# Gate and up of a mixture-of-experts kernel: seven half-size products for eight, with sums on VectorE and glu on GpSimd

## The chip, the cores and the metric

One core of a Trainium2 chip runs the kernel. The metric is the device time of one execution in microseconds (us), lower is better. All data are float32.

## The reference, cut to what matters

A block of a streaming encoder: attention and state-space heads, a mixture of experts, a gated embedding, for 1024 tokens of 1024 numbers. The change is in the experts. Each token goes to 4 of 32 experts; an expert multiplies its rows by a 1024 x 2048 matrix (gate and up), clamps, and multiplies by a 1024 x 1024 matrix (down):

```python
def clamped_swiglu(gu):
    gate = jnp.minimum(gu[:, :D_FF], SWIGLU_LIMIT)
    up = jnp.clip(gu[:, D_FF:], -SWIGLU_LIMIT, SWIGLU_LIMIT)
    return gate * jax.nn.sigmoid(SWIGLU_ALPHA * gate) * (up + 1.0)
...
        act = clamped_swiglu(xb @ w_gu[e] + b_gu[e])
        return act @ w_dn[e] + b_dn[e]
```

## The kernel before, in words

The rows of each expert are cut into passes of one of twelve widths (`WIDTHS`, L51). All passes of a width stand together, in the order of `WIDTHS`; each width is a loop (`Fori`) on every engine with a count known only at run time. With these inputs there are 33 passes: 4 over 96 rows, 5 over 108, 3 over 112, 5 over 120, 2 over 128, 1 over 232, 2 over 64, 1 over 200, 2 over 192, 1 over 168, 4 over 144, 3 over 136. "Wide" means over 128 rows (12 passes).

A pass, on each engine:
- **SyncE** loads the next expert's weights: eight chunks of gate and up, 1 MB each (`gu_chunk`, each as soon as TensorE is through with chunk f of this pass), then four of down.
- **TensorE** (`expert_pass`, L1987) goes through f = 0 to 7. For each f it makes gate and up of 128 columns: for each of the two, eight products over k into half of PSUM bank f % 2. In passes up to 128 rows each product is two, of 64 weight columns each (L1999), in wide ones it is one of 128 (L1996). It waits for chunk f, and for the bank to be free (`gu_evac`, two f behind). Then come the down products (L2014; L2027 for 96 and 64 rows) into banks 2 to 5, each f as soon as `act_ready` says that its column is there.
- **VectorE** (`wide_pass`, L1485) copies the bias (L1488, L1489), and for each f adds it and clamps (L1504, L1505, out of PSUM), waits for ScalarE's sigmoid, and multiplies (L1494, L1497). After f = 7 it transposes the rows of the next pass, which GpSimd gathered (L1478, two of 1024 elements), and then, when the down products are done, transposes the output for passes of the "turned" kinds (L1517, L1519): 108 to 128 rows and all wide ones.
- **ScalarE** makes the sigmoid (L925), f after f; it copies the output of 96- and 64-row passes (L911).
- **GpSimd** (`serve_pass`, L683) loads the bias of the next expert (L688), gathers the rows of the pass after next with indirect DMAs (L642) once the transposes are done, stores the output with four DMAs when it is ready (L695, L699), waits until these stores have landed (L705), and only then goes on to the next pass.

After the last pass the projections of the embedding (L2058) stand ahead of the gathers of all output rows (L720), the final gate (L2074) and the norms. Ahead of the passes lies the rest of the block, some 589 us.

## Time and profile before

| what | us |
|---|---|
| median of 3 runs | 2144.84 |
| fastest, slowest run | 2142.67, 2151.13 |
| the profiled execution | 2144.75 |
| its span on the core | 2143.2 |

The profile is of one execution. A group of instructions has one row: line, engine, operation, tiles, shape and count, then busy time of all, mean duration of one, and the idle time of the engine ahead of them with what ended it. A float32 product is two MATMUL records with two loads of weights, so a pair of 64-column products is four MATMUL records. "issue" means that nothing in the profile released the instruction. PE is TensorE, DVE VectorE, ACT ScalarE, POOL GpSimd, SP SyncE.

### The profile page before, as it was taken

To read this page: it belongs to the slowest core of one execution; us is meant where nothing else is said; L and a number is where in the kernel's file an instruction comes from. 1 tells how busy PE (TensorE), PEld (TensorE's weight loads), DVE (VectorE), ACT (ScalarE), POOL (GpSimd) and SP (SyncE) were. 2 spreads that over 40 slices of the span, in tenths; PEclk is the share of its full clock that TensorE was granted. 3 is DMA by queue.
4 is the path that set the end of the run, shared out by engine and by line. 5 is a ranking of instruction groups with operands and counts; after the bars stand their busy time and mean duration, and the time that the engine had idled before them with its cause. 6 is when DMAs were issued, how large, how long until landed. Compare 5 with 4: busy or idle time off the path is not lost.

```text
span 2143.2 us, 56799 instructions
## 1 busy us (share of the span) xinstructions
PE 2101.0 (98%) x23506; PEld 1747.5 (82%) x23506; DVE 1000.6 (47%) x2164; ACT 369.4 (17%) x768; POOL 600.5 (28%) x905
## 2 busy tenths in 40 slices
PE   9999999999799999999999999999999999999998
PEld 7545566544488999999999999899999999999443
DVE  4665467534644545454444442442223433343574
ACT  3120166501411101010000000010000000000444
POOL 0466678300123131313122120132112222222420
PEclk9999999999999999999999999999999999999999
DMA  5100011512399999999999985797667888885741
GB/s 213 46 19 13 6 61 39 194 53 75 108 410 416 418 416 420 412 375 366 351 348 348 338 332 206 287 412 269 231 228 262 299 313 303 306 315 199 256 157 40
DMA packets 101821, 528.25 MB, mean 246 GB/s; under 512 B 22328, under 2 KB 26216, under 8 KB 49616
## 3 DMA queue, kind: packets, MB, share of 16 engines
q1 hardware_dynamic: 76896, 465.58, 57.4%
q0 software_dynamic: 24816, 61.12, 8.3%
q8 instruction: 80, 1.31, 0.2%
q14 instruction: 29, 0.24, 0.0%
HBM read 496.06 MB, written 27.30 MB: 244 GB/s over the span
## 4 chain that ended last, share of the span: by engine, by line
PE 91%; DVE 3%; issue 2%; ACT 2%; DMA 1%; POOL 1%; POOLq 0%; DVEq 0%; SPq 0%; ACTq 0%
PE ps L1999 23%; PE ps L1996 20%; PE ps L2014 19%; PE ps L1703 5%; PE ps L2074 3%; PE ps L2027 3%; PE ps L1808 3%; PE ps L1692 3%; PE ps L1815 2%; PE ps L1722 1%; PE ps L1654 1%; PE ps L1788 1%; PE ps L1756 1%; PE ps L1687 1%; DVE x L1537 1%
## 5 line engine op out<-in xcount | busy, mean ns | idle before, releaser
L1999 PE MATMUL ps<-xT,wg 128*64 128x108 f32 (+5 forms) x10752 | 504.0, 256 | 9.4 <-issue 6.2
L1999 PEld LDWEIGHTS ps<-xT,wg 128*64 128x64 f32 x10752 | 500.4, 138 | 13.1 <-issue 13.1
L1996 PE MATMUL ps<-xT,wg 128*128 128x144 f32 (+5 forms) x3072 | 429.7, 303 | 0.0
L1996 PEld LDWEIGHTS ps<-xT,wg 128*128 128x128 f32 x3072 | 426.6, 190 | 2.0 <-issue 0.6
L2014 PE MATMUL ps<-actT,wd 128*64 128x108 f32 (+9 forms) x5376 | 410.7, 274 | 0.4 <-issue 0.4
L2014 PEld LDWEIGHTS ps<-actT,wd 128*64 128x64 f32 (+1 forms) x5376 | 406.5, 152 | 1.4 <-issue 0.6
L1504 DVE TENSOR_SCALAR gb<-ps,bcur 128x256 f32<-128x256 f32 x264 | 127.8, 484 | 470.8 <-PE ps L1996 245.7
L925 ACT ACTIVATE sg<-gb 128x256 f32<-128x256 f32 x264 | 110.1, 417 | 1209.8 <-DVE gb L1504 1209.8
L642 POOL DMA_INDIRECT xg<-normalised_rows,rowc x184 | 178.3, 969 | 74.0 <-issue 45.7
L672 POOL COPY rowc<-rowq 128x8 uint32 (+1 forms) x34 | 6.4, 189 | 581.8 <-DVE xT L1478 579.4
L1517 DVE STREAM_TRANSPOSE yb<-ps 128x1024 f32<-128x1024 f32 x27 | 33.7, 1250 | 290.6 <-PE ps L2014 290.6
L1494 DVE TENSOR_TENSOR tb<-gb,sg 128x256 f32<-128x256 f32 x264 | 112.3, 426 | 42.4 <-ACT sg L925 42.4
L1505 DVE TENSOR_SCALAR ub<-ps,bcur 128x256 f32<-128x256 f32 x264 | 125.5, 476 | 0.0
L1497 DVE SCALAR_TENSOR_TENSOR actT<-ub,tb 128x256 f32<-128x256 f32 x264 | 112.2, 425 | 9.1
L2074 PE MATMUL ps<-wpg,xnT 128*128 128x512 f32 x256 | 112.5, 595 | 2.4 <-ACT xnT L938 2.4
L688 POOL DMA_DIRECT2D bin__191<-in_b_exp x33 | 19.0, 576 | 305.9 <-issue 305.9
L2074 PEld LDWEIGHTS ps<-wpg,xnT 128*128 128x128 f32 x256 | 47.6, 190 | 61.6 <-issue 54.5
L699 POOL DMA_DIRECT2D expert_rows<-yb x108 | 62.3, 578 | 114.7 <-DVE yb L1519 64.5
L1478 DVE STREAM_TRANSPOSE xT<-xg 128x1024 f32<-128x1024 f32 x66 | 78.0, 1220 | 0.0
L1808 PE MATMUL ps<-wout,attnT 128*128 128x512 f32 x128 | 58.1, 597 | 0.0
L1815 PE MATMUL ps<-wout,ssmT 128*128 128x512 f32 x128 | 57.7, 593 | 0.0
L2027 PE MATMUL ps<-wd,actT 128*32 128x256 f32 x1024 | 57.1, 380 | 0.4 <-issue 0.4
(428 smaller groups left out, 1986.9 us busy)
## 6 DMA issues: line engine op xcount, KB each, us to landing
wg<-in_w_gu SPq DMA_DIRECT2D x264, 1024.0 KB, 7.4
wd<-in_w_dn SPq DMA_DIRECT2D x132, 1024.0 KB, 7.7
...
```

The source lines that it names most:

```text
L642: g.indirect_dma_start(xg[:, half, DQ * r:DQ * r + DQ], None, hs[:, :], bass.IndirectOffsetOnAxis(ap=rows[:, r, half:half + 1], axis=0)).t ...
L925: a.activation(sg[:, f % 2, :], gb[:, f % 2, :], ACT.Sigmoid, scale=1.702).then_inc(S("sig_ready"), 1)
L1494: v.tensor_tensor(tb[:, f % 2, :], gb[:, f % 2, :], sg[:, f % 2, :], ALU.mult).then_inc(S("tb_ready"), 1)
L1497: v.scalar_tensor_tensor(actT[:, f, :], ub[:, f % 2, :], -6.0, tb[:, f % 2, :], ALU.max, ALU.mult).then_inc(S("act_ready"), 1)
L1504: v.tensor_scalar(gb[:, f % 2, :], ps[:, f % 2, 0:W], bcur[:, f:f + 1], 7.0, ALU.add, ALU.min).then_inc(S("g_ready"), 1)
L1505: v.tensor_scalar(ub[:, f % 2, :], ps[:, f % 2, W:2 * W], bcur[:, 8 + f:9 + f], 8.0, ALU.add, ALU.min).then_inc(S("gu_evac"), 1)
L1808: ins = m.matmul(ps[:, WO_BANK[w], :], attnT[:, k, t * P:t * P + P], wout[:, k, n * 512:n * 512 + 512], start=(k == 0), stop=(k == 3))
L1996: ins = m.matmul(ps[:, f % 2, g_ * W:g_ * W + w], wg[:, f, k, g_, :], xT[:, k, 0:w], start=(k == 0), stop=(k == KT - 1))
L1999: ins = m.matmul(ps[c:c + 64, f % 2, g_ * W:g_ * W + w], wg[:, f, k, g_, c:c + 64], xT[:, k, 0:w], start=(k == 0), stop=(k == KT - 1))
L2014: ins = m.matmul(ps[c:c + cols, 2 + o_ // 2, W * (o_ % 2):W * (o_ % 2) + w], wd[:, f, P * o_ + c:P * o_ + c + cols], actT[:, f, 0:w], star ...
L2027: ins = m.matmul(ps[GR * j:GR * j + GR, 2 + r // 2, 256 * (r % 2):256 * (r % 2) + 256], actT[:, f, GR * r:GR * r + GR], down_cols(f, j, 1) ...
L2074: ins = m.matmul(ps[:, 2 + n, :], xnT[:, t % 2, k, :], wpg[:, k, n * 512:n * 512 + 512], start=(k == 0), stop=(k == KT - 1))
```

## The change: what it does

Gate and up of a wide pass are written as a product of 2 x 2 blocks: rows (even, odd) by depth (k 0 to 3, 4 to 7), and weights by the same two halves of the depth and gate, up. Strassen's form in Winograd's order takes seven products of a quarter of the size (half the rows, half the depth, gate's or up's columns) in place of eight, and sums ahead of and behind them.
- TensorE: `seven_products` for wide passes, each as pairs of 64 weight columns, into banks f % 2 and 6 + f % 2. From the third product on it waits for sums of weights (`t_first` for f of 0 and 1, `t_rest` for the others). Passes up to 128 rows wait for `t_first` too, ahead of gate and up.
- VectorE: per f four sums of weights of 4 x 128 elements (`weight_sums`, two f ahead; those of f = 0 and 1 of the next pass at the end of a turned pass, behind four sums of rows, `row_sums`), and four operations that put the seven products together (`seven_out`). It no longer clamps or multiplies in wide passes.
- GpSimd: bias, both clamps, the glu (`glu_out`, five operations for each f) in wide passes, at the head of `serve_pass`.
- ScalarE: a copy of the first product to SBUF for each f, ahead of the sigmoid.
- The 64-row passes go last instead of behind the 232-row pass.
- Semaphores of the preparation are merged (`prep_mm`, `prep_evac`, `stat_mm`), and the small tiles `gdT` and `bdn` move to make room.

```diff
 TOPK = 4
 W = 256
 FT = 8
-WIDTHS = (96, 108, 112, 120, 128, 232, 64, 200, 192, 168, 144, 136)
+WIDTHS = (96, 108, 112, 120, 128, 232, 200, 192, 168, 144, 136, 64)
 WMAX = max(WIDTHS)
 SPLITS = -(-T // WMAX)
 GR = 32
+HC = max(WIDTHS) // 2
+SLOT = 120
+STEPS = 2 * FT + 2 * FT + 3
 ND = 4
 DQ = D // ND
...
-        gb = at("gb", [P, 2, W], F32, o); o += 2048
-        ub = at("ub", [P, 2, W], F32, o); o += 2048
-        sg = at("sg", [P, 2, W], F32, o); o += 2048
-        tb = at("tb", [P, 2, W], F32, o); o += 2048
+        quad_b = at("quad_b", [P, 4, 2, W], F32, o); o += 8192
+        gb, ub, sg, tb = (quad_b[:, i] for i in range(4))
         xg = at("xg", [P, 2, D], F32, o); o += 8192
...
-        gdT = at("gdT", [P, 2, P], F32, R_S + 28928)
-        bdn = at("bdn", [P, D], F32, R_S + 24832)
+        gdT = at("gdT", [P, 2, P], F32, sums_at)
+        sx = at("sx", [P, 4, 4, HC], F32, o)
+        tw = at("tw", [P, 2, 4, 4, P], F32, o + 64 * HC)
+        assert o + 64 * HC + 16384 <= R_C
+        bdn = at("bdn", [P, D], F32, par_at)
...
             gather_pass(0, 1)
-            def serve_pass(b, form, blocks):
+            def glu_out(b, f, n):
+                z = f % 2
+                wait_at("gu_evac", b * FT + f + 3)
+                g.tensor_scalar(gb[:, z, 0:n], gb[:, z, 0:n], bcur[:, f:f + 1], 7.0, ALU.add, ALU.min).then_inc(S("g_ready"), 1)
+                g.tensor_scalar(ub[:, z, 0:n], ub[:, z, 0:n], bcur[:, 8 + f:9 + f], 8.0, ALU.add, ALU.min).then_inc(S("u_step"), 1)
+                wait_at("u_step", b * 2 * FT + 2 * f + 1)
+                g.tensor_scalar(ub[:, z, 0:n], ub[:, z, 0:n], -6.0, 1.0, ALU.max, ALU.mult)
+                wait_at("sig_ready", b * FT + f + 1)
+                g.tensor_tensor(tb[:, z, 0:n], gb[:, z, 0:n], sg[:, z, 0:n], ALU.mult).then_inc(S("u_step"), 1)
+                wait_at("u_step", b * 2 * FT + 2 * f + 2)
+                g.tensor_tensor(actT[:, f, 0:n], ub[:, z, 0:n], tb[:, z, 0:n], ALU.mult).then_inc(S("act_ready"), 1)
+            def serve_pass(b, form, blocks, n):
+                if n > P:
+                    wait_at("be_ld", b * 16 + 16)
+                    wait_at("act_ready", b * FT)
+                    g.tensor_copy(bcur[:, 0:8], bin_[:, 0:8])
+                    g.tensor_scalar(bcur[:, 8:16], bin_[:, 8:16], 1.0, 1.0, ALU.add, ALU.mult).then_inc(S("be_used"), 1)
+                else:
+                    pool.sem_inc(S("u_step"), 2 * FT)
                 e = pool.value_load(passrow[0:1, bass.ds(4 * b + 4, 1)], min_val=0, max_val=E - 1)
                 r0 = pool.value_load(passrow[0:1, bass.ds(4 * b + 1, 1)], min_val=0, max_val=ROWS)
                 wait_at("be_used", b + 1)
                 pool.dma_start(bin_[:, :], b_exp[bass.ds(e, 1)].rearrange("o p c -> (o p) c")).then_inc(S("be_ld"), 16)
+                if n > P:
+                    for f in range(FT):
+                        glu_out(b, f, n)
                 wait_at("rows1_ld", b * 64 + 64)
                 gather_pass(b, 2)
             for (form, blocks), c in runs_of(store_kind):
                 begin, end = end, pool.value_load(endi[0:1, c:c + 1], min_val=c + 1, max_val=MAXPASS)
                 with pool.Fori(begin, end) as b:
-                    serve_pass(b, form, blocks)
+                    serve_pass(b, form, blocks, max(w for w in WIDTHS if store_kind(w) == (form, blocks)))
             wait_at("be_ld", npass * 16 + 16)
             wait_at("rows0_ld", npass * 64 + 128)
             wait_at("rows1_ld", npass * 64 + 64)
...
             for c, w in enumerate(WIDTHS):
                 begin, end = end, act.value_load(endi[0:1, c:c + 1], min_val=c + 1, max_val=MAXPASS)
                 with act.Fori(begin, end) as b:
+                    if w <= P:
+                        act.sem_inc(S("p1_out"), FT)
                     for f in range(FT):
+                        if w > P:
+                            act.wait_ge(S("p1_mm"), b * FT + f + 1)
+                            if f >= 2:
+                                act.wait_ge(S("act_ready"), b * FT + f - 1)
+                            a.activation(sg[:, f % 2, 1:w:2], ps[:, 6 + f % 2, 0:w // 2], ACT.Copy).then_inc(S("p1_out"), 1)
                         act.wait_ge(S("g_ready"), b * FT + f + 1)
                         a.activation(sg[:, f % 2, :], gb[:, f % 2, :], ACT.Sigmoid, scale=1.702).then_inc(S("sig_ready"), 1)
...
+            steps = [0]
+            def step(b, ins):
+                steps[0] += 1
+                ins.then_inc(S("v_step"), 1)
+                dve.wait_ge(S("v_step"), b * STEPS + steps[0])
             v.memset(ones[:, :], 1.0).then_inc(S("ones_ready"), 1)
...
+            dve.sem_inc(S("t_first"), 1)
             dve.wait_ge(S("rows0_ld"), 64)
             v.transpose(xT[:, :, 0:GR * NGR].rearrange("p c (r j) -> p r c j", r=NGR),
                         xg[:, 0, 0:DQ * NGR].rearrange("p (r c i) -> p r c i", r=NGR, i=32)).then_inc(S("xt_evac"), 1)
-            def wide_pass(b, blocks=0):
+            def weight_sums(b, z, f):
+                b11, b12 = wg[:, f, 0:4, 0, :], wg[:, f, 0:4, 1, :]
+                b21, b22 = wg[:, f, 4:8, 0, :], wg[:, f, 4:8, 1, :]
+                t_ = lambda i: tw[:, z, i]
+                step(b, v.tensor_tensor(t_(0), b12, b11, ALU.subtract))
+                v.tensor_tensor(t_(2), b22, b12, ALU.subtract)
+                step(b, v.tensor_tensor(t_(1), b22, t_(0), ALU.subtract))
+                return v.tensor_tensor(t_(3), t_(1), b21, ALU.subtract)
+            def row_sums(b):
+                a11, a12 = xT[:, 0:4, 0:2 * HC:2], xT[:, 4:8, 0:2 * HC:2]
+                a21, a22 = xT[:, 0:4, 1:2 * HC:2], xT[:, 4:8, 1:2 * HC:2]
+                s_ = lambda i: sx[:, i]
+                step(b, v.tensor_tensor(s_(0), a21, a22, ALU.add))
+                v.tensor_tensor(s_(2), a11, a21, ALU.subtract)
+                step(b, v.tensor_tensor(s_(1), s_(0), a11, ALU.subtract))
+                return v.tensor_tensor(s_(3), a12, s_(1), ALU.subtract)
+            def seven_out(b, f, h):
+                z = f % 2
+                dve.wait_ge(S("gu_mm"), b * FT + f + 1)
+                if f >= 2:
+                    dve.wait_ge(S("act_ready"), b * FT + f - 1)
+                lo = ps[:, z, 0:4 * SLOT].rearrange("p (s t) -> p s t", t=SLOT)[:, :, 0:h]
+                hi = ps[:, 6 + z, 0:3 * SLOT].rearrange("p (s t) -> p s t", t=SLOT)[:, :, 0:h]
+                pair = tb[:, z, 0:2 * SLOT].rearrange("p (s t) -> p s t", t=SLOT)[:, :, 0:h]
+                u2, p1 = sg[:, z, 0:2 * h:2], sg[:, z, 1:2 * h:2]
+                dve.wait_ge(S("p1_out"), b * FT + f + 1)
+                step(b, v.tensor_tensor(quad_b[:, 0:4:2, z, 0:2 * h:2], hi[:, 1:3], p1.unsqueeze(1).to_broadcast([P, 2, h]), ALU.add))
+                step(b, v.tensor_tensor(pair, lo[:, 1:3], u2.unsqueeze(1).to_broadcast([P, 2, h]), ALU.add))
+                v.tensor_tensor(ub[:, z, 0:2 * h].rearrange("p (t s) -> p s t", s=2), pair, lo[:, 0:2], ALU.add)
+                v.tensor_tensor(gb[:, z, 1:2 * h:2], pair[:, 1], lo[:, 3], ALU.subtract).then_inc(S("gu_evac"), 1)
+            def rows_out(b, blocks):
+                dve.wait_ge(S("y_free"), b + 1)
+                dve.wait_ge(S("dn_mm"), b * 4 + 4)
+                yt = yb[:, :, :].rearrange("p h (c o i) -> p (h c) o i", c=4, i=32)
+                yp = ps[:, 2:6, :].rearrange("p k (z c i) -> p c (k z) i", z=2, i=32)
+                ins = v.transpose(yt[:, 0:4], yp[:, 0:4])
+                if blocks > 4:
+                    ins = v.transpose(yt[:, 4:blocks], yp[:, 4:blocks])
+                ins.then_inc(S("y_evac"), 1)
+            def rows_and_sums(b):
+                dve.wait_ge(S("rows0_ld"), b * 64 + 128)
+                dve.wait_ge(S("rows1_ld"), b * 64 + 64)
+                turn_in(0)
+                step(b, turn_in(1))
+                row_sums(b).then_inc(S("xt_evac"), 1)
+                for f in range(2):
...
+                    dve.wait_ge(S(f"in_ld{f}"), b * 16 + 64)
+                    ins = weight_sums(b, f, f)
+                ins.then_inc(S("t_first"), 1)
+            def seven_pass(b, blocks, h):
+                steps[0] = 0
+                for f in range(FT):
+                    seven_out(b, f, h)
+                    if f + 2 < FT:
+                        dve.wait_ge(S(f"in_ld{f + 2}"), b * 16 + 48)
+                        weight_sums(b, f % 2, f + 2).then_inc(S("t_rest"), 1)
+                rows_and_sums(b)
+                assert steps[0] == STEPS
+                rows_out(b, blocks)
+            def wide_pass(b, blocks=0, late=False):
+                if late:
+                    dve.wait_ge(S("act_ready"), b * FT)
+                dve.sem_inc(S("t_rest"), FT - 2)
+                steps[0] = 0
                 dve.wait_ge(S("be_ld"), b * 16 + 16)
                 v.tensor_copy(bcur[:, 0:8], bin_[:, 0:8])
                 v.tensor_scalar(bcur[:, 8:16], bin_[:, 8:16], 1.0, None, ALU.add).then_inc(S("be_used"), 1)
...
                     glu_out(f)
+                if blocks:
+                    rows_and_sums(b)
+                    dve.sem_inc(S("v_step"), STEPS - steps[0])
+                    rows_out(b, blocks)
+                    return
                 dve.wait_ge(S("rows0_ld"), b * 64 + 128)
                 dve.wait_ge(S("rows1_ld"), b * 64 + 64)
                 turn_in(0)
                 turn_in(1).then_inc(S("xt_evac"), 1)
-                if blocks:
-                    dve.wait_ge(S("y_free"), b + 1)
-                    dve.wait_ge(S("dn_mm"), b * 4 + 4)
-                    yt = yb[:, :, :].rearrange("p h (c o i) -> p (h c) o i", c=4, i=32)
-                    yp = ps[:, 2:6, :].rearrange("p k (z c i) -> p c (k z) i", z=2, i=32)
-                    ins = v.transpose(yt[:, 0:4], yp[:, 0:4])
-                    if blocks > 4:
-                        ins = v.transpose(yt[:, 4:blocks], yp[:, 4:blocks])
-                    ins.then_inc(S("y_evac"), 1)
+                dve.sem_inc(S("t_first"), 1)
+                dve.sem_inc(S("v_step"), STEPS - steps[0])
             end = 0
             for blocks, c in runs_of(turn_kind):
                 begin, end = end, dve.value_load(endi[0:1, c:c + 1], min_val=c + 1, max_val=MAXPASS)
                 with dve.Fori(begin, end) as b:
-                    wide_pass(b, blocks)
+                    if blocks > 4:
+                        seven_pass(b, blocks, max(w for w in WIDTHS if turn_kind(w) == blocks) // 2)
+                    else:
+                        wide_pass(b, blocks, end is not begin and c == NW - 1)
                 if c == runs_of(turn_kind)[0][1]:
                     link(v.tensor_tensor(smap[:, :, :], smap[:, :, :], stt[:, :].unsqueeze(1).to_broadcast([P, 8, 32]), ALU.add))
                     link(v.tensor_tensor(oh[:, :, :, :], oh[:, :, :, :], smap[:, :, :].unsqueeze(2).to_broadcast([P, 8, TOPK, 32]), ALU.mult))
...
+            def seven_products(b, f, h):
+                z = f % 2
+                even, odd = slice(0, 2 * h, 2), slice(1, 2 * h, 2)
+                a11, a12, a22 = xT[:, 0:4, even], xT[:, 4:8, even], xT[:, 4:8, odd]
+                b11, b21, b22 = wg[:, f, 0:4, 0], wg[:, f, 4:8, 0], wg[:, f, 4:8, 1]
+                for i, (bank, slot, rows, weights) in enumerate((
+                        (6 + z, 0, a11, b11), (6 + z, 1, a12, b21), (6 + z, 2, sx[:, 1, :, 0:h], tw[:, z, 1]),
+                        (z, 0, sx[:, 3, :, 0:h], b22), (z, 1, sx[:, 0, :, 0:h], tw[:, z, 0]), (z, 2, sx[:, 2, :, 0:h], tw[:, z, 2]), (z, 3, a22, tw[:, z, 3]))):
+                    if i == 3:
+                        ins.then_inc(S("p1_mm"), 1)
+                    if i == 2:
+                        if f < 2:
+                            pe.wait_ge(S("t_first"), b + 1)
+                        else:
+                            pe.wait_ge(S("t_rest"), b * (FT - 2) + f - 1)
+                    for k in range(4):
+                        for c in (0, 64):
+                            ins = m.matmul(ps[c:c + 64, bank, SLOT * slot:SLOT * slot + h], weights[:, k, c:c + 64], rows[:, k],
+                                           start=(k == 0), stop=(k == 3), skip_group_check=True)
+                ins.then_inc(S("gu_mm"), 1)
             def expert_pass(b, w):
                 pe.wait_ge(S("xt_evac"), b + 1)
+                if w <= P:
+                    pe.wait_ge(S("t_first"), b + 1)
+                    pe.sem_inc(S("p1_mm"), FT)
                 for f in range(FT):
                     pe.wait_ge(S(f"in_ld{f}"), b * 16 + 48)
                     pe.wait_ge(S("gu_evac"), b * FT + f + 1)
+                    if w > P:
+                        seven_products(b, f, w // 2)
+                        continue
                     for g_ in range(2):
                         for k in range(KT):
-                            if w > P:
-                                ins = m.matmul(ps[:, f % 2, g_ * W:g_ * W + w], wg[:, f, k, g_, :], xT[:, k, 0:w], start=(k == 0), stop=(k == KT - 1))
-                            else:
-                                for c in (0, 64):
-                                    ins = m.matmul(ps[c:c + 64, f % 2, g_ * W:g_ * W + w], wg[:, f, k, g_, c:c + 64], xT[:, k, 0:w],
-                                                   start=(k == 0), stop=(k == KT - 1))
+                            for c in (0, 64):
+                                ins = m.matmul(ps[c:c + 64, f % 2, g_ * W:g_ * W + w], wg[:, f, k, g_, c:c + 64], xT[:, k, 0:w],
+                                               start=(k == 0), stop=(k == KT - 1))
                     ins.then_inc(S("gu_mm"), 1)
                 pe.wait_ge(S("y_evac"), b + 1)
```

Left out: the merged semaphores, the places of tiles, and the lines around these parts.

## Rows read from the trace of the kernel before

**Rows 1.** The page: code queue of the DMA engines, and the chain by engine.
```profile
q8 instruction: 80, 1.31, 0.2%
...
PE 91%; DVE 3%; issue 2%; ACT 2%; DMA 1%; POOL 1%; POOLq 0%; DVEq 0%; SPq 0%; ACTq 0%
```

**Rows 2.** TensorE groups, shapes apart: busy us, mean ns | idle before, releaser.
```profile
L1996 PE MATMUL ps<-xT,wg 128*128 128x144 f32 x1024 | 126.1, 286 | 0.0
L1999 PE MATMUL ps<-xT,wg 128*64 128x108 f32 x2560 | 120.0, 256 | 0.0
...
L1996 PE MATMUL ps<-xT,wg 128*128 128x136 f32 x768 | 89.4, 279 | 0.0
...
L1996 PE MATMUL ps<-xT,wg 128*128 128x192 f32 x512 | 83.5, 326 | 0.0
...
L1996 PE MATMUL ps<-xT,wg 128*128 128x232 f32 x256 | 50.4, 360 | 0.0
...
L1996 PE MATMUL ps<-xT,wg 128*128 128x200 f32 x256 | 43.6, 333 | 0.0
...
L1996 PE MATMUL ps<-xT,wg 128*128 128x168 f32 x256 | 36.6, 306 | 0.0
```

**Rows 3.** Timeline of TensorE: start us, us, what, xcount [idle before].
```profile
780.06 12.00 PE L2014 MATMUL ps<-actT,wd 128*64 128x108 f32 x254
...
1372.07 3.94 PE L1999 MATMUL ps<-xT,wg 128*64 128x64 f32 x127 [1.30 <-issue]
1378.07 5.50 PE L1999 MATMUL ps<-xT,wg 128*64 128x64 f32 x127 [2.05 <-issue]
...
1394.58 15.15 PE L1999 MATMUL ps<-xT,wg 128*64 128x64 f32 x512
...
1708.33 31.52 PE L1996 MATMUL ps<-xT,wg 128*128 128x144 f32 x256
```

**Rows 4.** Timeline of GpSimd: output stores of a pass, bias load of the next.
```profile
1300.24 0.57 POOL L688 DMA_DIRECT2D bin__191<-in_b_exp  x1 [5.95 <-issue]
...
1385.00 0.58 POOL L688 DMA_DIRECT2D bin__191<-in_b_exp  x1 [14.14 <-issue]
...
1710.95 2.43 POOL L699 DMA_DIRECT2D expert_rows<-yb  x4 [2.82 <-DVE yb L1519]
1723.46 0.57 POOL L688 DMA_DIRECT2D bin__191<-in_b_exp  x1 [10.09 <-issue]
...
1948.59 0.58 POOL L688 DMA_DIRECT2D bin__191<-in_b_exp  x1 [5.12 <-issue]
```

**Rows 5.** VectorE groups, shapes apart.
```profile
L1494 DVE TENSOR_TENSOR tb<-gb,sg 128x256 f32<-128x256 f32 x264 | 112.3, 426 | 42.4 <-ACT sg L925 42.4
...
L1554 DVE TENSOR_TENSOR sgp<-ple_in,sgp 128x512 f32<-128x512 f32 x16 | 11.1, 693 | 20.1 <-ACT sgp L945 20.1
...
L1130 DVE TENSOR_TENSOR v_i<-phi_i,t 128x512 f32<-128x512 f32 x4 | 7.0, 1754 | 0.0
```

**Rows 6.** GpSimd groups, shapes apart.
```profile
L593 POOL TENSOR_TENSOR gel<-u 128x512 f32<-128x512 f32 x8 | 8.3, 1040 | 0.0
...
L581 POOL TENSOR_TENSOR p<-phi_i,t 128x512 f32<-128x512 f32 x4 | 6.8, 1704 | 44.0 <-DVE t L1126 44.0
...
L629 POOL TENSOR_SCALAR sc<-sc,rden 128x256 f32<-128x256 f32 x8 | 3.7, 480 | 0.6 <-DVE rden L1215 0.6
...
L629 POOL TENSOR_SCALAR sc<-sc,rden 128x128 f32<-128x128 f32 x8 | 2.9, 374 | 11.3 <-DVE rden L1215 11.3
...
L560 POOL TENSOR_TENSOR p<-phi_i,sq_i 128x256 f32<-128x256 f32 x4 | 2.5, 619 | 0.0
```

**Rows 7.** Timeline of VectorE at the end of a 108-row pass.
```profile
782.19 2.36 DVE L1478 STREAM_TRANSPOSE xT<-xg 128x1024 f32<-128x1024 f32 x2
```

**Rows 8.** ScalarE groups, shapes apart.
```profile
L925 ACT ACTIVATE sg<-gb 128x256 f32<-128x256 f32 x264 | 110.1, 417 | 1209.8 <-DVE gb L1504 1209.8
```

**Rows 9.** One stretch: us, PE, PEld, DVE, ACT, POOL busy (x), PEclk, DMA share, GB/s.
```profile
1379.20:1382.60 3.40, 3.40 (x72) 3.40 (x68) 2.21 (x6) 0.71 (x2) 0.00 (x0) 0.50 1.01 422
```

50 lines of the change are left out of this document (26 added, 24 removed).

## The prediction

> **What bounds the kernel now.** I read the page first: TensorE carries 91% of the chain that ended last [rows 1]. Then TensorE's groups with shapes kept apart: the gate and up products of the twelve passes over 128 rows (L1996) are six rows [rows 2], 31.5 us for each 144-row pass, 29.8 at 136, 41.75 at 192, 36.6 at 168, 43.6 at 200, 50.4 at 232; in none of them did TensorE wait. They sum to 429.6 us, and only these can shrink. So the question is what the other engines must now deliver inside them, and when: I read when GpSimd becomes free in a pass [rows 4], and what VectorE and GpSimd instructions take alone and beside each other [rows 5, 6]. In the tail and in the narrow passes TensorE is just as full, so every wait added there is paid.
>
> **The products.** A wide pass has 16 products of 2h columns per f over 128 weight columns; it gets 28 pairs of products of h columns, each pair two 64-column halves side by side. Narrow passes already run in such pairs: 64 columns took 118 ns a pair (15.15 us over 128 pairs) [rows 3], 108 columns 187 ns (120.0 us over 640) [rows 2]. On the line through them h = 68 gives 124 ns, 72: 130, 84: 149, 96: 168, 100: 174, 116: 200. A pass of 224 pairs is then 29.2 us at 144 rows, 27.9 at 136, 33.5 at 168, 37.6 at 192, 39.0 at 200, 44.8 at 232. The saving is small at the small widths, as a short pair costs more than its columns: 4x2.3 + 3x1.9 + 3.1 + 2x4.2 + 4.6 + 5.6 = 36.6 us in all. That is what the change can bring at most.
>
> **GpSimd comes late.** The clamps and glu move from VectorE to GpSimd, whose program for a pass begins only when the output rows of the pass before have landed in HBM. In the second 144-row pass gate and up begin at 1708.33 [rows 3]; GpSimd issues the four output stores from 1710.95, waits 10.09 us for them, and issues the bias load at 1723.46 [rows 4], 15.1 us into the pass, when half of gate and up is done. Until now nothing urgent stood behind that wait. Now the first clamp does, about 1.1 us after that load's issue (0.57 us of it the load itself, the rest the two bias copies, an estimate). Where the wait was 5.95 us (into the 232-row pass) the load comes at some 11 us, where it was 5.12 (into the last 136-row pass) at 10, and behind the 232-row pass, with 14.14 us, at 19.5 [rows 4]; in the new order the 200-row pass stands there.
>
> What queues behind it decides. ScalarE's program is: copy out product one of f=0, sigmoid of f=0, copy of f=1, and so on. The sigmoid waits for GpSimd's first clamp, so the copy of f=1 waits too, so VectorE's sums out of f=1 wait, and TensorE may not start f=3 before these have freed the bank. The sums out of f=1 end at the bias load + 1.1 + a clamp 0.39 (144 elements between the rows of 128 and 256 [rows 6]) + sigmoid 0.42 [rows 8] + copy 0.3 + three hand-offs of 0.1 (VectorE's wait for a sigmoid was 42.4 us over 264 [rows 5]) = load + 2.5, + the sums out themselves, O. O is three operations of 2h elements and one of h: by 426 ns at 256 and 693 at 512 [rows 5], with 0.1 us for own waits, 1.26 us at 144, 1.44 at 192, 1.58 at 232. At 144 rows that is 18.9 us, where TensorE has been through three f since 10.9: it stands still for 8 us.
>
> **VectorE's sums.** For each f it adds four sums of weights, 512 elements from two SBUF tiles each: 4 x 0.69 = 2.77 us alone [rows 5]. But such an operation took 1754 ns where GpSimd's operations ran beside it, and GpSimd's 1704 where it takes 1040 alone [rows 5, 6]; 693 + 1040 = 1733, so the two took turns, each waiting for the other's whole instruction. GpSimd's five operations for an f become ready just when VectorE turns to the weights: three one-input clamps (0.39 us at 144, 0.43 at 192, 0.46 at 232) fall between the four sums, the two products (0.43 to 0.58) beside the next O, which reads PSUM. So S, the sums of weights, is 2.77 + 3x0.39 = 3.93 us at 144 and 136, 4.05 at 192 and 168, 4.15 at 232. Bound from below: no turns, 2.77. I take the turns, since the rows show them operation by operation.
>
> After the sums out of f=1 come S for f=3, then four times O+S (f=4 to 7), then the five products of f=7 that wait for the last sums, R = 5/7 of an f (2.6 us at 144, 2.5 at 136, 3.0, 3.3, 3.5 and 4.0 up to 232). Gate and up: 144 rows 18.9 + 3.9 + 4x5.19 + 2.6 = 46.1 us, 14.6 more than now; 136: 46.0, +16.2 twice, and +11.2 in the last; 168: 47.9, +11.3; 192: 48.2, +6.4 twice; 200: 53.2, +9.6; 232: 15.1 + 4.2 + 22.9 + 4.0 = 46.2, -4.2. **Sum: 58.4 + 32.4 + 11.2 + 11.3 + 12.8 + 9.6 - 4.2 = +131.5 us.** With S at 2.77 the same sum is +64.
>
> **The narrow passes.** VectorE's row sums and the sums of weights of the next f=0 and f=1 are made at the end of every turned pass, and a narrow pass waits for them. After a 108-row pass's gate and up VectorE is through with the transposes 4.5 us into the down products [rows 7, 3]; four row sums of 464 elements (0.64 each) and eight sums of weights add 8.0, so 12.5 us, against 12.0 of down products [rows 3]. Five such passes at +0.6 are +3; the ten wider ones have longer down products and hide it. GpSimd's gathers lie beside these sums; between nothing and one turn each I take nothing.
>
> **The order, the code and the clock.** The two 64-row passes at the end save one transpose, but the last stores there wait longer for GpSimd's gathers, which a 7 us down part doesn't cover: +2 us (0 to 4). Semaphores merged and tiles moved in the preparation cost nothing: no instruction is added before the loops. When a loop is first entered TensorE stood idle 1.30 and 2.05 us after each 127 products and as many loads [rows 3] with no releaser shown; I read it as one packet of code (80 of them, 1.31 MB [rows 1]). A wide loop gets 896 products for gate and up in place of 256; here VectorE's pace leaves time for that code, so 0 (to 3 us in each of six loops). The Trainium skill, "Runtime: NRT & Kernel Launch", section Instruction fetch mechanics, calls crossing such a block mostly hidden; by that the 64-row pass would have had no idle time, which its rows contradict.
> After the 2.05 us of idle time the granted clock was 0.50 for 3.4 us [rows 9], and 127 products took 5.50 us instead of 3.94 [rows 3], 1.56 lost. TensorE will now idle 8 us and then over a microsecond in each f. I take one such loss for eleven passes, +17 us; bounds: nothing, where VectorE is the later anyway, and 40.
>
> In all 131.5 + 3 + 2 + 17 = +153 us. The profiled execution took 2144.75 us with a span of 2143.2; the median of the runs is 2144.84, so no correction. 2144.75 + 153 = **2298 us**.
>
> **Rivals.**
> (1) Sums and clamps don't hinder each other: S = 2.77 and no loss by the clock, +64 + 5 = 2214 us. For it: the clamps read one SBUF tile only, and the turns are seen between operations of other shapes. Against: the 1754 ns.
> (2) The wide loop's code, some 2048 products and loads, outgrows what stays loaded; the largest now is 1536 (108 rows, 512 + 256 products and as many loads), which ran five times without a gap. Then every wide pass is paced by code, about 6 us per 127 products (3.94 + 2.05) [rows 3], some 48 us of gate and up: hardly more than VectorE's 46, so +2 to +5 for a pass, 2330 us. The Trainium skill, in the same section of "Runtime: NRT & Kernel Launch", puts TensorE's buffer at 2048 instructions, which speaks for this rival; no run here shows that figure.
> (3) Faster: the store's wait is short, so that GpSimd starts before TensorE ends f=1. It decides at a bias load by 5 us into the pass, with S undisturbed. Then 144 and 136 come out even (O+S = 4.03 us per f against 3.65 of products), and 168 to 232 keep their 21.7 us: 2144.75 - 21.7 + 5 = 2128 us. Against: the shortest of the waits read puts the load at 10 us.
>
> **How the numbers follow.** Forecast 0.58, rival 1 0.17, rival 2 0.13, rival 3 0.06; 0.06 for what lies between rivals 1 and 3. The range takes in the forecast with its bounds, rival 2, and most of rival 1: 2205 to 2345. A measurement of this kernel tells about 0.5% from no change. Faster 0.06, same 0.03, slower 0.91.
>
> **What would show it.** Right: in each wide pass but the 232-row one TensorE idles some 8 us ahead of f=3 on VectorE's sums out; ScalarE's second copy starts just behind its first sigmoid; GpSimd's first clamp stands some 16 us into the pass; VectorE's sums of weights average about 1 us in place of 0.69; gate and up of a 144-row pass take 44 to 48 us. Wrong: an early first clamp, sums at 0.69 us, or TensorE without gaps in the wide passes. Fewer output rows in flight, so that the stores land sooner, would make it milder than I say.

## The result and the profile after

| what | us |
|---|---|
| median after, 4 runs (range) | 2298.98 (2294.41 to 2304.86) |
| median before, 4 runs beside them | 2147.76 |
| ratio, 95% interval | 1.0713 (1.069 to 1.0737) |
| span of the profiled execution | 2293.8 |

The change is 7% slower. Between the two profiled executions the span grew by 150.6 us, and from the start of each pass to the start of the next that is: +136.4 in the twelve wide passes (forecast: 131.5 for waits and 17 for the clock), +0.9 in the 64-row passes, +4.6 in the narrow ones from the second on (forecast 3), +10.0 from the end of the last down product to the end (forecast 2 for the order), -1.3 up to the start of the second pass. The sum came out as the prediction said, and that is luck: two of its terms were wrong by tens of us in opposite directions, as the rows below and the experiments show. The six first passes of a width grew by 78.5 us (the prediction's waits give 53.9 for them), the six later ones by 57.9 (77.6).

Of all runs one, of e4 below, was in the chip's slow state (2947.73 us at a lower granted clock) and is left out of its row.

The page after, queue of code and chain by engine, against [rows 1]:

```profile
q8 instruction: 172, 2.82, 0.5%
...
PE 69%; issue 10%; POOL 9%; DVE 5%; DMA 4%; ACT 2%; POOLq 1%; DVEq 0%; SPq 0%; ACTq 0%
```

TensorE fell from 91% of the chain to 69%. GpSimd and VectorE were expected there; the 10% of "issue" (time that nothing in the profile ended) and twice the packets of code were not.

TensorE in the first 144-row pass and into the second (timeline: start us, us, what, count, idle time before and what ended it), against the 31.52 us without a gap in [rows 3]:

```profile
1649.13 1.27 PE L2126 MATMUL ps<-xT,wg 128*64 128x72 f32 x32
...
1672.41 2.19 PE L2126 MATMUL ps<-xT,wg 128*64 128x72 f32 x32 [11.29 <-DVE quad_b L1565]
...
1686.03 0.72 PE L2126 MATMUL ps<-sx,tw 128*64 128x72 f32 x16 [1.16 <-DVE tw L1539]
...
1698.45 15.95 PE L2160 MATMUL ps<-actT,wd 128*128 128x144 f32 x128
1718.59 1.34 PE L2126 MATMUL ps<-xT,wg 128*64 128x72 f32 x17 [4.18 <-issue]
1722.17 1.10 PE L2126 MATMUL ps<-xT,wg 128*64 128x72 f32 x14 [2.25 <-issue]
```

Two different kinds of gap matter. Ahead of f = 3 (1672.41) TensorE waits 11.29 us for VectorE's sums out, as forecast. At the return of the loop (1718.59) it stands 4.18 us, and 2.25 us again one stretch later, and nothing releases it. All of the six widths' first passes have the first gap (5.1 us at 232 rows, 5.7, 5.6, 5.9, 11.3, and 10.0 at 136). None of the six later passes of a width has it; each of those has the second (2.7 us at 192 rows, 3.8 to 4.2 in the others, and 2.1 to 3.4 us of "issue" inside gate and up). Small waits for sums of weights stand in both, up to 1.3 us in an f (1686.03). Gate and up took 49.4 us in the first 144-row pass and 39.1 to 40.2 in the later three. The granted clock was at its lower level, 0.50 (1.2 of 2.4 GHz), in the 4.41 us behind such a stop (window: us, then PE, PEld, DVE, ACT, POOL busy with counts, PEclk, DMA share, GB/s):

```profile
1718.59:1723.00 4.41, 2.16 (x32) 2.06 (x34) 0.00 (x0) 0.00 (x0) 2.34 (x4) 0.50 0.86 288
```

ScalarE, then GpSimd, in the same first pass (timelines):

```profile
1650.95 0.24 ACT L960 ACTIVATE quad_b<-ps 128x72 f32<-128x72 f32 x1 [13.88 <-PE ps L2126]
1670.59 0.42 ACT L962 ACTIVATE quad_b<-quad_b 128x256 f32<-128x256 f32 x1 [19.39 <-POOL quad_b L694]
1670.91 0.22 ACT L960 ACTIVATE quad_b<-ps 128x72 f32<-128x72 f32 x1
```

```profile
1652.75 2.39 POOL L729 DMA_DIRECT2D expert_rows<-yb  x4
1666.90 0.19 POOL L708 COPY bcur<-bin__188 128x8 f32<-128x8 f32 x1 [11.76 <-issue]
...
1669.08 0.61 POOL L715 DMA_DIRECT2D bin__188<-in_b_exp  x1 [1.81 <-issue]
1669.78 0.78 POOL L694 TENSOR_SCALAR quad_b<-quad_b,bcur 128x144 f32<-128x144 f32 x1
1670.64 0.77 POOL L695 TENSOR_SCALAR quad_b<-quad_b,bcur 128x144 f32<-128x144 f32 x1
1671.61 0.70 POOL L697 TENSOR_SCALAR quad_b<-quad_b 128x144 f32<-128x144 f32 x1 [0.20 <-POOL quad_b L695]
...
1674.90 1.10 POOL L694 TENSOR_SCALAR quad_b<-quad_b,bcur 128x144 f32<-128x144 f32 x1
...
1679.79 1.09 POOL L694 TENSOR_SCALAR quad_b<-quad_b,bcur 128x144 f32<-128x144 f32 x1
```

This is the forecast chain, row by row: stores issued, 11.76 us of waiting until they land, bias copies, bias load 19.95 us into the pass (forecast 15.1), first clamp, sigmoid, and ScalarE's second copy directly behind that sigmoid, 20 us after its first. From then on GpSimd is never idle for long and begins an f every 4.9 us (1674.90 to 1679.79). Its one-input clamps take 0.70 to 0.78 us where none of VectorE's sums runs beside them; the forecast had 0.39.

VectorE's groups after, shapes apart (busy us, mean ns | idle before), against the 693 ns of [rows 5]:

```profile
L1538 DVE TENSOR_TENSOR tw<-wg,tw 128x512 f32<-128x512 f32 x126 | 106.3, 844 | 0.0
L1537 DVE TENSOR_TENSOR tw<-wg 128x512 f32<-128x512 f32 x126 | 101.9, 809 | 4.4
L1539 DVE TENSOR_TENSOR tw<-tw,wg 128x512 f32<-128x512 f32 x126 | 93.0, 738 | 4.4
L1536 DVE TENSOR_TENSOR tw<-wg 128x512 f32<-128x512 f32 x126 | 90.2, 716 | 0.0
...
L1562 DVE TENSOR_TENSOR quad_b<-ps,quad_b 128x144 f32<-128x144 f32 x56 | 17.2, 308 | 128.3 <-ACT quad_b L960 67.8 <-PE ps L2126 60.5
```

The sums of weights are stretched beside GpSimd, but by 0.02 to 0.15 us in the mean and not by a whole clamp each: 0.78 us in the mean of all four, where the prediction had about 1.

### The profile page after: what moved, and what is told of

Same layout as the page of the kernel before. It is cut to its first block, busy times and chain, and to the rows that moved or that the text cites. A ratio compares the mean times of both kernels' runs of the same rounds, so it can differ in the third digit from the quotient of the medians.

```text
span 2293.8 us, 74973 instructions
## 1 busy us (share of the span) xinstructions
PE 2111.1 (92%) x31186; PEld 1742.1 (76%) x31186; DVE 1384.5 (60%) x2752; ACT 383.7 (17%) x864; POOL 1034.8 (45%) x1409
## 4 chain that ended last, share of the span: by engine, by line
PE 69%; issue 10%; POOL 9%; DVE 5%; DMA 4%; ACT 2%; POOLq 1%; DVEq 0%; SPq 0%; ACTq 0%
PE ps L2145 22%; PE ps L2160 16%; PE ps L1824 5%; PE ps L2126 4%; DMA expert_rows<-yb 3%; PE ps L2220 3%; POOL quad_b L694 3%; PE ps L1929 2%; PE ps L1813 2%; PE ps L1936 2%; PE ps L2173 2%; POOL quad_b L699 2%; POOL quad_b L695 2%; PE ps L1843 1%; PE ps L1775 1%
## 5 line engine op out<-in xcount | busy, mean ns | idle before, releaser
L2145 PE MATMUL ps<-xT,wg 128*64 128x108 f32 (+5 forms) x10752 | 499.4, 256 | 14.9 <-issue 11.6
L2145 PEld LDWEIGHTS ps<-xT,wg 128*64 128x64 f32 x10752 | 495.0, 137 | 20.3 <-issue 20.1
L962 ACT ACTIVATE quad_b<-quad_b 128x256 f32<-128x256 f32 x264 | 110.1, 417 | 1126.2 <-DVE quad_b L1624 623.2
L2126 PE MATMUL ps<-sx,tw 128*64 128x72 f32 (+5 forms) x4608 | 215.9, 243 | 46.4 <-DVE tw L1539 40.7
L2126 PEld LDWEIGHTS ps<-sx,tw 128*64 128x64 f32 x4608 | 192.8, 143 | 55.5 <-DVE tw L1539 49.1
L2126 PE MATMUL ps<-xT,wg 128*64 128x72 f32 (+5 forms) x3072 | 146.9, 248 | 80.4 <-DVE quad_b L1565 43.7
L1624 DVE TENSOR_SCALAR quad_b<-ps,bcur 128x256 f32<-128x256 f32 x168 | 81.3, 484 | 230.0 <-PE ps L2145 230.0
L2126 PEld LDWEIGHTS ps<-xT,wg 128*64 128x64 f32 x3072 | 134.8, 145 | 84.3 <-DVE quad_b L1565 44.8
L679 POOL COPY rowc<-rowq 128x8 uint32 (+1 forms) x34 | 10.3, 302 | 312.6 <-DVE sx L1549 241.6
L694 POOL TENSOR_SCALAR quad_b<-quad_b,bcur 128x144 f32<-128x144 f32 (+3 forms) x96 | 106.1, 1105 | 14.2 <-DVE quad_b L1565 5.5
L1538 DVE TENSOR_TENSOR tw<-wg,tw 128x512 f32<-128x512 f32 x126 | 106.3, 844 | 0.0
L1537 DVE TENSOR_TENSOR tw<-wg 128x512 f32<-128x512 f32 x126 | 101.9, 809 | 4.4
L1539 DVE TENSOR_TENSOR tw<-tw,wg 128x512 f32<-128x512 f32 x126 | 93.0, 738 | 4.4
L1536 DVE TENSOR_TENSOR tw<-wg 128x512 f32<-128x512 f32 x126 | 90.2, 716 | 0.0
L695 POOL TENSOR_SCALAR quad_b<-quad_b,bcur 128x144 f32<-128x144 f32 (+3 forms) x96 | 86.2, 898 | 8.7
```

The costliest lines, as they stand in the source:

```text
L694: g.tensor_scalar(gb[:, z, 0:n], gb[:, z, 0:n], bcur[:, f:f + 1], 7.0, ALU.add, ALU.min).then_inc(S("g_ready"), 1)
L695: g.tensor_scalar(ub[:, z, 0:n], ub[:, z, 0:n], bcur[:, 8 + f:9 + f], 8.0, ALU.add, ALU.min).then_inc(S("u_step"), 1)
L962: a.activation(sg[:, f % 2, :], gb[:, f % 2, :], ACT.Sigmoid, scale=1.702).then_inc(S("sig_ready"), 1)
L1537: v.tensor_tensor(t_(2), b22, b12, ALU.subtract)
L1538: step(b, v.tensor_tensor(t_(1), b22, t_(0), ALU.subtract))
L1539: return v.tensor_tensor(t_(3), t_(1), b21, ALU.subtract)
```

## The experiments

Each time is given over the kernel before of the same chip and job ("over before"); the changed kernel itself is 151 us over.

| run | what it is | over before, us | ratio (95%) | code packets |
|---|---|---|---|---|
| e1 | before, 64-row passes last | +11.6 | 1.0046 (1.0028, 1.0063) | 80 |
| e2 | after, stores' wait moved back | +101.1 | 1.0449 (1.0414, 1.0483) | 172 |
| e3 | before, half-size products alone | +52.4 | 1.0228 (1.0197, 1.0258) | 170 |
| e4 | as e3, 128 columns in one | +174.7 | 1.0804 (1.0759, 1.0849) | 89 |
| e5 | as e3, f < 6 | +40.4 | 1.0195 (1.0178, 1.0212) | 147 |
| e6 | e2 without sums of weights | +53.7 | 1.0239 (1.0221, 1.0256) | 172 |
| e7 | e2, clamps as multiplications | +63.2 | 1.0287 (1.0270, 1.0304) | 172 |
| e8 | as e3, f < 4 | -9.3 | 0.9958 (0.9943, 0.9974) | 95 |
| e9 | all mended, seven products for f < 4 | +49.1 | 1.0216 (1.0189, 1.0242) | 104 |
| e10 | after, ScalarE's copy one f ahead | +127.3 | 1.0602 (1.0584, 1.0620) | 172 |

**The order alone (e1).**

```diff
-WIDTHS = (96, 108, 112, 120, 128, 232, 64, 200, 192, 168, 144, 136)
+WIDTHS = (96, 108, 112, 120, 128, 232, 200, 192, 168, 144, 136, 64)
```

> The kernel before with the 64-row passes last, nothing else. My account of the change puts its longer tail (TensorE waits 9.3 us for the first normed rows there, 1.4 before) down to the order: the last pass is so short that GpSimd gathers and stores behind it. Then +8 to +11 us, about 2155 us. Rival: the tail is longer because of the other parts (clock, late GpSimd); then within 3 us of before, and no idle time over 3 us ahead of the first norms.

It cost 11.6 us, where the prediction had 2. The changed kernel's tail shows how (timelines of GpSimd and of TensorE):

```profile
2128.98 2.13 POOL L725 DMA_DIRECT2D expert_rows<-yb  x4
2141.76 1.02 POOL L750 DMA_INDIRECT yg<-expert_rows,slots  x1 [10.65 <-issue]
```

```profile
2161.64 1.94 PE L2211 MATMUL ps<-cst,xn 128*128 128x128 f32 x8 [9.28 <-DVE xn L1669]
```

The last stores go out 5.4 us after the last down product (2123.6), behind the gathers that a 7 us down part doesn't cover; the gathers of the output rows wait 10.65 us for their landing, and the projections that hid this are through 9.28 us too early. In e1 itself these are 11.58 and 10.27 us, in the kernel before 6.30 and 1.36.

**The wait for the stores (e2).**

```diff
-                pool.wait_ge(S("y_st"), b * 64 + 64)        # behind the stores of the pass
-                pool.sem_inc(S("y_free"), 1)
...
                 if n > P:
                     for f in range(FT):
                         glu_out(b, f, n)
+                pool.wait_ge(S("y_st"), b * 64 + 64)
+                pool.sem_inc(S("y_free"), 1)
                 wait_at("rows1_ld", b * 64 + 64)
```

> The changed kernel, but GpSimd waits for the landing of a pass's stores behind the clamps of the next pass instead of ahead of them. If GpSimd's lateness is the main cost, the 5 to 11 us that TensorE waits for VectorE's sums out ahead of f=3 in first passes of a width go, and later passes shorten too: some 50 to 70 us less than the change, 2230 to 2250 us. Rival: the code of the wide loop, fetched again in each pass, paces TensorE: then the idle time moves to issue, and the gain stays under 25 us.

(Four small loads ahead of the loops raise the semaphore to its first value.) The run took 50 us less than the changed kernel. The gap ahead of f = 3 is gone from all first passes (144 rows: 69.5 us to 57.2; 136: 66.5 to 56.0). In the first 144-row pass the bias load comes 8.3 us in, and f = 3 starts without a wait (timelines of GpSimd and of TensorE; the pass starts at 1624.16):

```profile
1632.48 0.61 POOL L717 DMA_DIRECT2D bin__188<-in_b_exp  x1 [1.37 <-issue]
```

```profile
1635.99 1.22 PE L2129 MATMUL ps<-xT,wg 128*64 128x72 f32 x32
1639.01 0.72 PE L2129 MATMUL ps<-sx,tw 128*64 128x72 f32 x16 [1.80 <-DVE tw L1542]
```

The later passes gained nothing (144 rows: 61.8, 61.0, 55.0 against 59.4, 59.2, 56.0), where the expectation had them shorter: the wait had not stood in them. So the late GpSimd was worth 50 us, and something else holds the later passes.

**The products alone (e3).** The kernel before with the 28 pairs straight from rows and weights; sums, putting together and VectorE's new work are left out.

> The kernel before, but TensorE makes in wide passes 28 pairs of half-size products per f in place of 16 products, straight from rows and weights; the sums ahead of them and behind them are left out, VectorE clamps and multiplies as before. Products alone, without any code cost: 2145 - 37 = 2108 us. If the wide loop's code (2048 products and loads) no longer stays loaded: 4 us of idle time without a releaser at each return of a loop, half clock behind it, and gate and up of first passes near 40 us or more; then 2150 to 2200 us, no gain at all.

The products by themselves lose 52 us, where the prediction had them save 36.6. With nothing else changed, the gaps at the returns are there (timeline of TensorE, second and third 144-row pass):

```profile
1695.01 15.95 PE L2021 MATMUL ps<-actT,wd 128*128 128x144 f32 x128
1715.37 1.66 PE L1998 MATMUL ps<-xT,wg 128*64 128x72 f32 x22 [4.41 <-issue]
1719.49 13.82 PE L1998 MATMUL ps<-xT,wg 128*64 128x72 f32 x383 [2.46 <-issue]
...
1771.32 1.70 PE L1998 MATMUL ps<-xT,wg 128*64 128x72 f32 x22 [4.47 <-issue]
```

Nothing in the profile releases TensorE at these gaps, which points to its own instructions: a wide loop now has 2048 products and loads, counted as the records of the profile (8 x 224 for gate and up, 256 for down). The next experiments test that.

**Fewer products and loads in the loop (e4, e5, e8).** The same products, with all 128 columns in one (1152 in the loop), or in halves for f < 6 (1728) or f < 4 (1408); the same work is left out as in e3.

```diff
+                    if w > P and f < 4:          # e5: f < 6; e3, e4: every f
+                        h = w // 2
+                        for i in range(7):
+                            for k in range(4):
+                                for c in range(0, P, 64):          # e4: one product of 128 columns
...
```

> As the one with the products alone, but each product over all 128 weight columns: 28 products per f, 1152 products and loads in a wide loop, fewer than the 1536 that stayed loaded before. If code is what costs there, the idle time without a releaser at the loop's return goes. The products themselves: 28 of h columns by the rate of the old ones (246 ns for 144 columns, 1.7 ns a column) would be 27.5 us for a 144-row pass and 2105 us in all; if a load of 128 weight columns is the longer (190 ns a record, two records), some 190 to 240 ns a product, 43 to 54 us a pass, 2200 to 2290 us.

> Products alone as above (half-size pairs, sums left out, clamps and glu on VectorE), but for f of 0 to 5 only; f = 6 and 7 by the old products. A wide loop then has 1728 products and loads instead of 2048. If the loop's size is what cost 4 us at each return and the half clock behind it, and 1728 still stay loaded, that idle time goes and six eighths of the 36.6 us are gained: 2118 us. Rival: the idle time comes with any seven-product loop, or 1728 are too many as well; then 4 us without a releaser at each return and about 2170 to 2200 us.

> The kernel before with the 28 pairs of half-size products for f = 0 to 3 alone, straight from rows and weights, and the 16 products as before for f = 4 to 7 (sums and the putting together of the products are left out, so the numbers of wide passes are not the reference's). A wide loop has 4 x 224 + 4 x 64 + 256 = 1408 products and loads, fewer than the 1536 of the 108-row loop, which runs without idle time. If the size of the loop's code is what made the half-size products lose 52 us in all eight f and 40 us in six: no idle time at the returns of the 144- and 136-row loops, no half clock in their later passes, 144-row gate and up 30.3 to 30.9 us against 31.5, code queue 90 to 125 packets, and the time 2126 to 2138 us against some 2148 (half of the 36.6 us by the pairs' price is 18). If short pairs themselves were what cost the time (something that every product brings): a loss of about 4/7 of the 52 us, 2170 to 2180, with idle time in the later passes too.

e4 has no gap at any return, and still is the slowest (TensorE's groups, shapes apart):

```profile
L1998 PE MATMUL ps<-xT,wg 128*128 128x72 f32 x1792 | 200.6, 273 | 0.0
...
L1998 PE MATMUL ps<-xT,wg 128*128 128x116 f32 x448 | 50.3, 273 | 0.0
```

Gate and up take 50.2 us whether a product has 72 or 116 columns, 224 ns for each of 224 products: here the rows do not set the pace. That is why the change needs halves, and so twice the instructions. The Trainium skill, "TensorE: Matmul & The Clock Gate", section LDWEIGHTS (loading the stationary operand), gives a load columns / 1.2 ns; two loads of 128 columns would be 213 ns, an estimate by that page, and the 224 ns agree. By the same formula the four loads of a pair of 64 columns would be 213 ns too, and e8's pairs took 123.5 ns at 68 columns and 134 at 72: for pairs the measurement differs. So that the load of 128 columns is what sets e4's pace is likely, and not shown.

In e5 the 192-row loop came back without a gap (60.7 us twice), but the 144- and 136-row loops stood 4.0 to 5.7 us at each return (timeline of TensorE, return of the 192-row loop, then of the 144-row loop):

```profile
1514.91 20.96 PE L2023 MATMUL ps<-actT,wd 128*128 128x192 f32 x128
...
1704.56 1.70 PE L1998 MATMUL ps<-xT,wg 128*64 128x72 f32 x22 [5.71 <-issue]
```

In e8 none did (timeline of TensorE, second 144-row pass into the third):

```profile
1702.83 15.01 PE L1998 MATMUL ps<-xT,wg 128*64 128x72 f32 x448
1717.78 15.95 PE L2005 MATMUL ps<-xT,wg 128*128 128x144 f32 x128
1733.56 15.85 PE L2023 MATMUL ps<-actT,wd 128*128 128x144 f32 x128
1749.33 15.01 PE L1998 MATMUL ps<-xT,wg 128*64 128x72 f32 x448
```

and it is the one variant that is faster than before, by 9.3 us. It leaves out the sums, so it is no version of the kernel.

The packets of code say the same. e4 and e8 enlarge each of six wide loops from 768 to 1152 and 1408: 2304 and 3840 products and loads more, and 9 and 15 packets more, 256 to a packet both times, each fetched once. e3 by that count would have 80 + 30 = 110; it has 170, 60 more for its six returns, ten packets each. e5 would have 102 or 103 and has 147, nine for each of five returns. The times of the packets in the traces confirm it: ten fall in each of the six later passes of e3, the first 2.7 to 2.9 us ahead of the pass's first product, nine in each of the five of e5 that stood, and at most one in those that did not stand (e5's second 192-row pass, all six of e8). So in these loops the code is fetched again when TensorE jumps back to the start. The Trainium skill, "Runtime: NRT & Kernel Launch", section Instruction fetch mechanics, gives blocks of 256 instructions, and the packets agree. It also says that a taken branch to a target outside the current window of two pages forces a fetch before execution goes on; e3's returns look like that, but loops of 1408 and 1536 products and loads, more than two such blocks, came back without a fetch, so for TensorE the measured limit is higher. The same section's buffer of 2048 instructions would make e5's 1728 fit; it held for the 192-row loop and not for the other two. Why these differ was not settled.

**The sums and the clamps (e6, e7), both on e2.** e6 leaves out VectorE's sums of weights (plain weights in their place); e7 replaces GpSimd's additions, minima and maxima by multiplications, so its activations are other numbers.

```diff
-                step(b, v.tensor_tensor(t_(0), b12, b11, ALU.subtract))          # e6: all four
...
-                g.tensor_scalar(gb[:, z, 0:n], gb[:, z, 0:n], bcur[:, f:f + 1], 7.0, ALU.add, ALU.min)
+                g.tensor_scalar(gb[:, z, 0:n], gb[:, z, 0:n], bcur[:, f:f + 1], 1.0, ALU.mult, ALU.mult)          # e7: all three
```

> The kernel with the later store wait, without VectorE's sums of weights (TensorE takes plain weights; the output is another). GpSimd's five operations for an f should fall from 4.9 us together to 3.9 (0.77, 0.77, 0.70, 0.49, 0.49 and the gaps between them), as nothing takes turns with them; gate and up of the first 144-row pass from 37.2 to about 33 us, narrow passes back by 4 to 5 us in all; 2190 to 2220 us. Rival: sums and clamps don't hinder each other, or the code paces TensorE anyway: only the 5 us of the narrow passes, 2240 us.

> The kernel with the later store wait; GpSimd's three clamps are multiplications of the same shape instead (add and min, max and mult left out). My prediction priced a clamp of 144 elements at 0.39 us from multiplications; the changed kernel shows 0.70 to 0.77 with VectorE away. If min and max are what makes it, they fall to about 0.39 and GpSimd's f to 3.7 to 4.0 us; VectorE's sums are then the later one at 4.0 or more; gate and up of the first 144-row pass 34 to 36 us; 2215 to 2240 us. Rival: the operation's kind doesn't matter: clamps stay at 0.70 to 0.77 and the time at 2246.

The sums were worth 47 us (5.6 of them in the narrow passes), the kind of clamp 38; gate and up of the first 144-row pass went from 37.2 us (e2) to 31.1 and 33.8. GpSimd's groups at 144 rows in the changed kernel, in e6 and in e7:

```profile
L694 POOL TENSOR_SCALAR quad_b<-quad_b,bcur 128x144 f32<-128x144 f32 x56 | 58.4, 1043 | 10.4 <-DVE quad_b L1565 5.5
...
L697 POOL TENSOR_SCALAR quad_b<-quad_b 128x144 f32<-128x144 f32 x56 | 42.5, 760 | 10.9 <-POOL quad_b L695 10.9
```

```profile
L695 POOL TENSOR_SCALAR quad_b<-quad_b,bcur 128x144 f32<-128x144 f32 x56 | 43.5, 776 | 38.5 <-DVE quad_b L1562 34.0
...
L698 POOL TENSOR_SCALAR quad_b<-quad_b 128x144 f32<-128x144 f32 x56 | 41.1, 733 | 10.9 <-POOL quad_b L696 10.9
```

```profile
L699 POOL TENSOR_SCALAR quad_b<-quad_b 128x144 f32<-128x144 f32 x56 | 25.1, 448 | 10.9 <-POOL quad_b L697 8.2 <-ACT quad_b L965 2.7
```

The first clamp takes 1043 ns beside the sums and 776 without them. The third takes 733 to 760 as a maximum and 448 as two multiplications, in means with and without VectorE's sums beside it. With none beside them e7's three take 0.39, 0.39 and 0.31 us: the price in the prediction came from GpSimd rows that only multiplied [rows 6], and holds for those.

**ScalarE's queue (e10).** The changed kernel with the copy of f + 1 ahead of the sigmoid of f.

> The changed kernel with one edit: ScalarE copies the first product of f + 1 ahead of the sigmoid of f, in place of behind it. If this queue is what kept TensorE ahead of f = 3, the wait on VectorE's sums out moves to f = 4 in the first pass of each width (where the sums out of f = 2 need GpSimd's glu of f = 0) and gets 2 to 4 us shorter, and VectorE's 0.5 us waits for the copy go: 15 to 30 us less in all, 2270 to 2285 us against 2299. Rival: GpSimd's late start and its 4.9 us per f set the pace whatever ScalarE does: the wait is as long, only elsewhere, and the time is 2290 to 2300.

The run took 24 us less. In the first 144-row pass the wait moved from f = 3 to f = 4, where GpSimd's glu of f = 0 is needed, and was no shorter (timeline of TensorE):

```profile
1669.43 2.19 PE L2126 MATMUL ps<-xT,wg 128*64 128x72 f32 x32 [11.90 <-DVE quad_b L1565]
```

All first passes gained 2.7 to 4.3 us (144: 69.5 to 66.8, 232: 78.9 to 75.0, 192: 73.9 to 69.7), the later ones less, by shorter waits for sums.

**All mended (e9).** Seven products for f < 4 with the sums, the late wait of e2, sums for the next pass only where a wide one can follow.

```diff
-WIDTHS = (96, 108, 112, 120, 128, 232, 200, 192, 168, 144, 136, 64)
+WIDTHS = (96, 108, 112, 128, 232, 64, 200, 192, 168, 144, 136, 120)
...
-                    if w > P:
+                    if w > P and f < FS:          # FS = 4; the 16 products of before for the others
                         seven_products(b, f, w // 2)
```

> Computes the whole reference. The seven products with VectorE's sums and GpSimd's clamps and glu for f = 0 to 3 of a wide pass alone; f = 4 to 7 with the 16 products of before and VectorE's clamps and glu; GpSimd waits for the landing of the stores behind its clamps; sums for a next pass only at the end of passes that a wide one may follow; order of widths 96, 108, 112, 128, 232, 64, 200, 192, 168, 144, 136, 120. If loop code, the wait for the stores, the sums for narrow passes and the order are the whole loss, nothing is left but the 9 us that the products for f = 0 to 3 alone gained: 2136 to 2146 us against some 2148, no idle time at loop returns, 46.5 us for each repeated 144-row pass and 14 us less of GpSimd work in each than in the changed kernel. Rival: four f in a row at GpSimd's 4.9 us per f against 3.8 us of products still hold TensorE up ahead of f = 3 to 6, 2 to 4 us in each wide pass: 2160 to 2185 us, with idle time on VectorE's sums out or clamps in every wide pass.

The rival had it in kind, and the run was slower still than its range: +49 us. TensorE and GpSimd in its third 144-row pass (timelines):

```profile
1592.54 1.27 PE L2143 MATMUL ps<-xT,wg 128*64 128x72 f32 x32 [0.61 <-DVE quad_b L1572]
1595.73 0.72 PE L2143 MATMUL ps<-sx,tw 128*64 128x72 f32 x16 [1.92 <-DVE tw L1546]
...
1598.40 15.95 PE L2162 MATMUL ps<-xT,wg 128*128 128x144 f32 x128
```

```profile
1594.43 1.10 POOL L697 TENSOR_SCALAR quad_b<-quad_b,bcur 128x144 f32<-128x144 f32 x1
...
1598.61 0.77 POOL L697 TENSOR_SCALAR quad_b<-quad_b,bcur 128x144 f32<-128x144 f32 x1
...
1602.44 0.78 POOL L697 TENSOR_SCALAR quad_b<-quad_b,bcur 128x144 f32<-128x144 f32 x1
```

No wide loop pauses at its return, but TensorE still waits some 2.5 us at f = 3 (0.61 ahead of it, 1.92 ahead of its third product), and repeated 144-row passes take 49.0 to 50.4 us against 47.0 before. GpSimd's f takes 3.83 us (1598.61 to 1602.44) once VectorE has no sums left to make. Of the 58.6 us by which its profiled execution's span is longer than before's, 29 lie in the wide passes, 8.5 in the 64-row ones, where the second waited 5.31 us for VectorE's sums, and 11.9 in the 120-row loop, now last, which stood at its last return (timeline of TensorE):

```profile
1992.37 0.67 PE L2167 MATMUL ps<-xT,wg 128*64 128x120 f32 x4 [6.25 <-issue]
```

No version that computes the whole result came out below the kernel before; e8's 9.3 us, without any sums, are the most that any run gained.

## Why the prediction came out, and where it was wrong

- **GpSimd comes late, and ScalarE's copy queues behind the sigmoid: right in kind,** and shown by e2 (50 us) and e10 (24 us). Even with the early start of e2 (in its later passes the load comes 3.6 to 5.8 us in) the kernel is 101 us over, so rival 3 was out for another reason than the one given. The size was off in each first pass by when the bias load came: 19.95 us into the first 144-row pass against 15.1, and gate and up 49.4 us against 46.1; 18.2 into the 232-row pass against 11, and 53.7 against 46.2.
- **"TensorE will now idle 8 us" in eleven passes: wrong in six.** The later pass of a width starts some 4 us late after the loop's return and runs its first products slowly, so GpSimd's load, 8.4 us into the second 144-row pass (1727.03) and 7.8 to 10.3 into all six, no longer holds it up. The wait for the stores was hidden by a delay that the prediction did not have. It was also shorter there, 3.2 to 5.4 us against 8.3 to 11.8 ahead of first passes; why is not shown. The 232-row pass, which the prediction left out of the eleven, waited 5.1 us.
- **"VectorE's pace leaves time for that code, so 0": the step that failed.** By e8's pairs (134 ns at 72 columns, 123.5 at 68, 175 at 96, 210 at 116) all eight f would have saved about 25 us, not 36.6; they lost 52. So by difference, an estimate, the code cost some 77 us by itself; 44 of them are idle time without a releaser in the six later passes of e3. Rival 2 had the mechanism, with a chance of 0.13, and misjudged where it is paid: a first pass streams its code nearly unhindered (32.0 us for gate and up in e3), and it is the jump back that costs, 4 us at once and as much again behind it with half the clock. The waits counted in six passes where they did not stand covered the code counted at nothing, 131.5 + 17 against 136.4: the total is luck.
- **S = 3.93 us by whole turns, clamps at 0.39 us: both sizes wrong, the period nearly right by luck.** The four sums took 3.3 us in the first 144-row pass (0.68 + 0.87 + 0.98 + 0.76), the clamps 0.70 to 1.10; the 0.39 was the price of a multiplication (e7). VectorE was not the bound alone: it waited 0.5 us in each f for ScalarE's copy, and GpSimd paced the loop at 4.89 us against the 5.19 of O + S. That sums and clamps hinder each other stands (e6, e7); rival 1, which had them free of each other, does not.
- **The clock:** forecast as 1.56 us lost per pass; the window above shows half the clock for 4.41 us at one return alone. How much it cost apart from the waits was not separated.
- **Narrow passes:** +4.6 us against 3, 3.6 of them in the 108-row passes and 1.3 in the 112-row ones, which the prediction had at nothing. **The order:** 11.6 (e1) against 2: the term had the later stores, and not that output gathers, norm and final gate stand behind them.

Taken off one after the other, the wait for the stores is worth 50 us and the sums of weights 47, which leaves e6's 54 over the kernel before. The products with their code (52) and the order (12), each measured alone, come to 64: these parts do not simply add.
